# Sixty expert rows weighted on VectorE instead of TensorE in a two-layer sequence trunk

**Profile.** The page is one execution under the profiler, slowest core; times in us unless marked ns, Lnnn a source line. Parts: engine busy times, 40 slices in busy tenths (PEclk is TensorE's granted clock), DMA queues, the critical chain, the costliest instruction groups (busy, mean ns, idle before and its releaser), DMA issues.

```text
span 3651.0 us, 38701 instructions
## 1 busy us (share of the span) xinstructions
PE 3143.0 (86%) x10776; PEld 1772.5 (49%) x10776; DVE 2535.5 (69%) x6594; ACT 1136.8 (31%) x3683; POOL 2275.5 (62%) x2052
## 2 busy tenths in 40 slices
PE   7666779889889979989889979989989987777777
PEld 5555556346345536636355536635635533332332
DVE  3353179988975498896836499897884567777754
ACT  2221223333333333343314333333332322222222
POOL 0000046776777766776757766676777767777776
PEclk9777799999999989999989989999999998999999
DMA  4003279999899999998999999998999989999998
GB/s 164 35 1 99 69 275 389 331 338 334 316 367 401 380 365 385 357 357 289 317 365 389 392 335 388 365 348 291 352 323 398 403 315 397 402 409 408 405 407 356
DMA packets 347957, 1188.01 MB, mean 325 GB/s; under 512 B 34528, under 2 KB 75488, under 8 KB 341984
## 3 DMA queue, kind: packets, MB, share of 16 engines
q0 software_dynamic: 294912, 1073.87, 77.9%
q1 hardware_dynamic: 52832, 111.67, 8.5%
HBM read 1183.31 MB, written 2.10 MB: 325 GB/s over the span
## 4 chain that ended last, share of the span: by engine, by line
PE 25%; DVE 7%; DMA 7%; POOL 7%; issue 4%; ACT 2%; ACTq 0%; DVEq 0%; SPq 0%
PE ps L2188 8%; PE ps L2192 7%; DMA arena<-in_peer_u,arena 6%; POOL arena L2090 4%; POOL arena L2082 3%; DVE arena L2110 2%; PE ps L1553 2%; PE ps L1837 2%; PE ps L400 1%; PE ps L404 1%; DMA arena<-in_w_out 1%; PE ps L1601 0%; PE ps L1739 0%; ACT arena L309 0%; PE ps L1668 0%
## 5 line engine op out<-in xcount | busy, mean ns | idle before, releaser
L2082 POOL DMA_INDIRECT arena<-in_peer_u,arena x1024 | 1132.0, 1105 | 840.5 <-DVE arena L1945 486.3
L2110 DVE SCALAR_TENSOR_TENSOR arena<-arena 128x1024 f32<-128x1024 f32 x1024 | 1251.6, 1223 | 403.1 <-DMA arena<-in_peer_u,arena 341.4
L2090 POOL DMA_INDIRECT arena<-in_peer_v,arena x1024 | 1143.3, 1116 | 518.1 <-PE ps L2192 313.5
L2188 PE MATMUL ps<-arena 128*128 128x512 f32 x2048 | 1129.8, 635 | 225.3 <-ACT arena L2173 172.6
L2192 PE MATMUL ps<-arena 128*128 128x512 f32 x2048 | 1100.7, 620 | 1.0 <-ACT arena L1775 1.0
L2188 PEld LDWEIGHTS ps<-arena 128*128 128x128 f32 x2048 | 375.1, 198 | 609.1 <-ACT arena L2173 295.0
L2192 PEld LDWEIGHTS ps<-arena 128*128 128x128 f32 x2048 | 395.6, 198 | 360.4 <-issue 338.8
L2173 ACT ACTIVATE arena<-arena 128x128 f32<-128x128 f32 x1024 | 391.9, 392 | 448.0 <-DVE arena L2138 236.7
L2161 ACT ACTIVATE arena<-arena 128x4 f32<-128x4 f32 x256 | 75.7, 296 | 661.3 <-DVE arena L2132 660.9
L400 PE MATMUL ps<-arena 128*128 128x256 f32 x896 | 232.8, 388 | 2.4 <-DVE arena L340 1.4
L400 PEld LDWEIGHTS ps<-arena 128*128 128x128 f32 x896 | 171.2, 194 | 100.7 <-issue 83.1
(11 more groups left out here) (351 smaller groups left out, 3378.5 us busy)
## 6 DMA issues: line engine op xcount, KB each, us to landing
arena<-in_w_in SPq DMA_DIRECT2D x36, 1024.0 KB, 8.1
arena<-in_w_out SPq DMA_DIRECT2D x16, 1024.0 KB, 22.0
arena<-in_peer_wq SPq DMA_DIRECT2D x16, 1024.0 KB, 16.5
arena<-in_peer_u,arena POOLq DMA_INDIRECT x1024, 6.8
arena<-in_peer_v,arena POOLq DMA_INDIRECT x1024, 6.7
arena<-in_w_in SPq DMA_DIRECT2D x8, 848.0 KB, 12.5
arena<-in_w_in SPq DMA_DIRECT2D x4, 1120.0 KB, 7.9
arena<-in_w_in SPq DMA_DIRECT2D x4, 1040.0 KB, 6.6
```

The source lines that it names most:

```text
L2082: pool.indirect_dma_start(u[:, g % RING_U, :], None, K.dram["peer_u"], bass.IndirectOffsetOnAxis(idx[:, (g // TILE) % 2, g % TILE:g % TILE ...
L2090: pool.indirect_dma_start(v[:, g % RING_V, :], None, K.dram["peer_v"], bass.IndirectOffsetOnAxis(idx[:, (g // TILE) % 2, g % TILE:g % TILE ...
L2110: nc.vector.scalar_tensor_tensor(u[:, s % RING_U, :], u[:, s % RING_U, :], 1.0, hb[:, (s // TILE) % 2, :], ALU.mult, ALU.mult, accum_out=d ...
L2188: nc.tensor.matmul(K.ps[:, 0, :], diag[:, g % RING_DIAG, :], v[:, g % RING_V, 0:512], start=(g % TILE == 0), stop=(g % TILE == TILE - 1), ...
```

**Starting point.**

| what | value |
|---|---|
| time, median of 3 runs (lowest to highest) | 3645.86 us (3644.85 to 3650.03) |
| the profiled execution: its time, its span | 3652.29 us, 3651.0 us |
| busy: PE, DVE, ACT, POOL | 86%, 69%, 31%, 62% |
| mean granted TensorE clock | 0.935 of full |
| second matmul of a step (L2192), mean of one | 620 ns |
| diagonal on ScalarE (L2173), mean of one | 392 ns |
| HBM over the span | 325 GB/s |
| first and last expert matmul start | 517.2 us, 3645.6 us |

**Reference program.**

```python
def peer_ffn(h, w_query, sub_keys, u_tab, v_tab):
    ...
        gate = jax.nn.softmax(top, axis=-1)
        act = jax.nn.gelu(jnp.einsum("bthkd,btd->bthk", u_tab[eidx], hb).astype(jnp.float32))
        coef = (gate * act).astype(hb.dtype)
        return jnp.einsum("bthk,bthkd->btd", coef, v_tab[eidx])

def reference(x, mem, ...):
    for l in range(DEPTH):
        ...
        x = x + jnp.concatenate([y_a, y_b, y_c, y_d], axis=-1).astype(x.dtype) @ w_out[l]
        x = x + memory_xattn(...)
        x = x + peer_ffn(rms_norm(x, ffn_norm[l]), peer_w_query[l], peer_sub_keys[l], peer_u[l], peer_v[l])
    return x
```

**Patch.** In halves 0, 1 and 2, every eighth row from row 103 on (103, 111, ..., 255: 20 per half, 60 in all; 4 in a half's first tile and 16 in its second) is no longer multiplied by TensorE. ScalarE makes no diagonal for it, and TensorE runs neither matmul. VectorE runs one `scalar_tensor_tensor` of 128x1024 that multiplies the `v` block by its coefficient and adds it to `x` in place. It comes in the same step, after VectorE's coefficient work, eight steps behind the dot product of the same row. A new semaphore `dve_sum` counts these rows; the waits on `v_free` and `diag_done` count the others. The woven order of all other work and the number of steps stay.

```diff
@@ -62,6 +62,26 @@
 
 RING_U, RING_V, RING_DIAG = 6, 8, 4
 AHEAD, LAG_DIAG, LAG_V = 5, 6, 8
+
+
+def on_dve(g):
+
+    half, row = divmod(g, 2 * TILE)
+    return half < 3 and row >= 96 and row % 8 == 7
+
+
+DVE_BEFORE = [0]
+for _g in range(GATHERS):
+    DVE_BEFORE.append(DVE_BEFORE[-1] + on_dve(_g))
+
+
+def dve_sums(n):
+
+    return DVE_BEFORE[n]
+
+
+def pe_sums(n):
+    return n - DVE_BEFORE[n]
 
 
 
@@ -1896,7 +1916,9 @@
             t = tile_of(c)
             if t >= 2:
                 yield E.summed(TILE * (t - 1))
-                act.wait_ge(K.v_free, TILE * (t - 1))
+                act.wait_ge(K.v_free, pe_sums(TILE * (t - 1)))
+                if dve_sums(TILE * (t - 1)):
+                    act.wait_ge(K.dve_sum, dve_sums(TILE * (t - 1)))
             yield a.inc(nc.scalar.activation(hb[:, t % 2, :], y[:, c, :], ACT.Copy), ("h placed", c), n=D)
 
         def finish(n):
@@ -1947,7 +1969,9 @@
             dve.wait_ge(S.act_done, S.mark("act", ("copied", n)))
             if hd == 0 and t >= 2:
                 yield E.summed(TILE * (t - 1))
-                dve.wait_ge(K.v_free, TILE * (t - 1))
+                dve.wait_ge(K.v_free, pe_sums(TILE * (t - 1)))
+                if dve_sums(TILE * (t - 1)):
+                    dve.wait_ge(K.dve_sum, dve_sums(TILE * (t - 1)))
             idx = K.region("idx", 2, P)[:, t % 2, hd * PK:(hd + 1) * PK].bitcast(u32)
             for i in range(2):
                 src = sc[:, n % 2, i, :]
@@ -2085,8 +2109,10 @@
             yield
             g = s - 1
             if 0 <= g < GATHERS:
-                if g >= RING_V:
-                    pool.wait_ge(K.v_free, g - RING_V + 1)
+                if g >= RING_V and on_dve(g - RING_V):
+                    pool.wait_ge(K.dve_sum, dve_sums(g - RING_V + 1))
+                elif g >= RING_V:
+                    pool.wait_ge(K.v_free, pe_sums(g - RING_V + 1))
                 pool.indirect_dma_start(v[:, g % RING_V, :], None, K.dram["peer_v"],
                                         bass.IndirectOffsetOnAxis(idx[:, (g // TILE) % 2, g % TILE:g % TILE + 1], 0)
                                         ).then_inc(K.v_arrived[g % RING_V], 16)
@@ -2095,7 +2121,7 @@
     def vector(self):
         K, nc = self.K, self.K.nc
         dve = nc.vector
-        u, hb, x = K.region("u", RING_U, D), K.region("h", 2, D), K.region("x", NT, D)
+        u, v, hb, x = K.region("u", RING_U, D), K.region("v", RING_V, D), K.region("h", 2, D), K.region("x", NT, D)
         gate = K.region("gate", 2, P)
         dots, sq, xg, z, coef = (K.at(AT["dots"] + 16 * i, 16) for i in range(5))
         for s in range(-AHEAD, GATHERS + LAG_V + 2):
@@ -2112,7 +2138,9 @@
             g = s - LAG_V - 1
             if g >= 0 and g % TILE == TILE - 1:
                 t = g // TILE
-                dve.wait_ge(K.v_free, g + 1)
+                dve.wait_ge(K.v_free, pe_sums(g + 1))
+                if dve_sums(g + 1):
+                    dve.wait_ge(K.dve_sum, dve_sums(g + 1))
                 nc.vector.tensor_tensor(x[:, t % NT, :], x[:, t % NT, :], K.ps[:, 0:2, :].rearrange("p b n -> p (b n)"), ALU.add).then_inc(K.x_done, 1)
                 self.added_n = t + 1
             yield
@@ -2134,8 +2162,20 @@
                     dve.wait_ge(K.sig_done, G + 1)
                     dve.wait_ge(K.xg_done, G + 1)
                     if G >= 4:
-                        dve.wait_ge(K.diag_done, 4 * (G - 3))
+                        dve.wait_ge(K.diag_done, pe_sums(4 * (G - 3)))
+                        if dve_sums(4 * (G - 3)):
+                            dve.wait_ge(K.dve_sum, dve_sums(4 * (G - 3)))
                     nc.vector.tensor_tensor(coef[:, at], xg[:, at], z[:, at], ALU.mult).then_inc(K.coef_done, 1)
+            g = s - LAG_V
+            if 0 <= g < GATHERS and on_dve(g):
+                dve.wait_ge(K.coef_done, g // 4 + 1)
+                dve.wait_ge(K.v_arrived[g % RING_V], 16 * (g // RING_V + 1))
+                if dve_sums(g):
+                    dve.wait_ge(K.dve_sum, dve_sums(g))
+                if g >= TILE:
+                    dve.wait_ge(K.x_done, g // TILE)
+                xt = x[:, (g // TILE) % NT, :]
+                nc.vector.scalar_tensor_tensor(xt, v[:, g % RING_V, :], coef[:, g % 16:g % 16 + 1], xt, ALU.mult, ALU.add).then_inc(K.dve_sum, 1)
             yield
 
     def scalar(self):
@@ -2166,11 +2206,11 @@
                     act.wait_ge(K.sig_steps, 3 * G + 3)
                     nc.scalar.activation(z[:, at], z[:, at], ACT.Exp, scale=-1.0).then_inc(K.sig_done, 1)
             g = s - LAG_DIAG
-            if 0 <= g < GATHERS:
+            if 0 <= g < GATHERS and not on_dve(g):
                 act.wait_ge(K.coef_done, g // 4 + 1)
-                if g >= RING_DIAG:
-                    act.wait_ge(K.v_free, g - RING_DIAG + 1)
-                nc.scalar.activation(diag[:, g % RING_DIAG, :], ident, ACT.Copy, scale=coef[:, g % 16:g % 16 + 1]).then_inc(K.diag_done, 1)
+                if pe_sums(g) >= RING_DIAG:
+                    act.wait_ge(K.v_free, pe_sums(g) - RING_DIAG + 1)
+                nc.scalar.activation(diag[:, pe_sums(g) % RING_DIAG, :], ident, ACT.Copy, scale=coef[:, g % 16:g % 16 + 1]).then_inc(K.diag_done, 1)
             yield
 
     def tensor(self):
@@ -2179,18 +2219,22 @@
         v, diag = K.region("v", RING_V, D), K.region("diag", RING_DIAG, P)
         for s in range(-AHEAD, GATHERS + LAG_V + 2):
             g = s - LAG_V
-            go = 0 <= g < GATHERS
+            go = 0 <= g < GATHERS and not on_dve(g)
+            last = TILE - 1
+            while go and on_dve(g // TILE * TILE + last):
+                last -= 1
             if go:
-                pe.wait_ge(K.diag_done, g + 1)
+                pe.wait_ge(K.diag_done, pe_sums(g) + 1)
                 pe.wait_ge(K.v_arrived[g % RING_V], 16 * (g // RING_V + 1))
                 if g % TILE == 0 and g:
                     pe.wait_ge(K.x_done, g // TILE)
-                nc.tensor.matmul(K.ps[:, 0, :], diag[:, g % RING_DIAG, :], v[:, g % RING_V, 0:512], start=(g % TILE == 0), stop=(g % TILE == TILE - 1),
+                nc.tensor.matmul(K.ps[:, 0, :], diag[:, pe_sums(g) % RING_DIAG, :], v[:, g % RING_V, 0:512], start=(g % TILE == 0), stop=(g % TILE == last),
                                  skip_group_check=True)
             yield
             if go:
-                nc.tensor.matmul(K.ps[:, 1, :], diag[:, g % RING_DIAG, :], v[:, g % RING_V, 512:D], start=(g % TILE == 0), stop=(g % TILE == TILE - 1),
+                nc.tensor.matmul(K.ps[:, 1, :], diag[:, pe_sums(g) % RING_DIAG, :], v[:, g % RING_V, 512:D], start=(g % TILE == 0), stop=(g % TILE == last),
                                  skip_group_check=True).then_inc(K.v_free, 1)
+            if 0 <= g < GATHERS:
                 self.summed_n = g + 1
             self.at = s + 1
             yield
@@ -2347,8 +2391,8 @@
     K.both = lambda a, b: lambda: a() and b()
     K.mix, K.att = Stream(K, "mix"), Stream(K, "att")
     K.experts = Experts(K)
-    K.u_free, K.v_free, K.x_done, K.sq_done, K.xg_done, K.z_made, K.sig_steps, K.sig_done, K.coef_done, K.diag_done = (
-        nc.alloc_semaphore(n) for n in ("u_free", "v_free", "x_done", "sq_done", "xg_done", "z_made", "sig_steps", "sig_done", "coef_done", "diag_done"))
+    K.u_free, K.v_free, K.dve_sum, K.x_done, K.sq_done, K.xg_done, K.z_made, K.sig_steps, K.sig_done, K.coef_done, K.diag_done = (
+        nc.alloc_semaphore(n) for n in ("u_free", "v_free", "dve_sum", "x_done", "sq_done", "xg_done", "z_made", "sig_steps", "sig_done", "coef_done", "diag_done"))
     K.u_arrived = [nc.alloc_semaphore(f"u_arrived{i}") for i in range(RING_U)]
     K.v_arrived = [nc.alloc_semaphore(f"v_arrived{i}") for i in range(RING_V)]
     s = AT["small"]
```

**Predicted.** Gathers were taken to bound the DMA-bound stretches, nearly full TensorE and VectorE the others, some 8 of 15. A gain of 25 us less about 9 us of VectorE delay made 16 us: 3630 us, range 3604 to 3657.

**Effect.** About level: a run takes 0.37% less time than it did.

In one series of 15 runs each, the changed kernel took 3640.41 us (median; 3628.96 to 3648.78) and the kernel before 3653.85 us. The ratio is 0.9963 with a 95% interval of 0.9950 to 0.9976: 0.37% or 13.5 us faster. The first three of the 15 runs of before had a median of 3645.86 us; the ratio is what counts, and 0.9963 of that is 3632.4 us.

What follows compares the result with a forecast made beforehand.

Steps and rivals of the forecast that it cites:

- The price of a row on TensorE: Two matmuls of 635 and 620 ns off TensorE for each of 60 rows, 75 us in all.
- The bound of 40 us: In some 8 of 15 stretches of 100 us, not DMA-bound: four moved rows each, 5 us, if TensorE alone set the pace.
- TensorE's term: In the stretches that TensorE leads, from about step 96 of the first three halves: 25 us gained.
- VectorE's term: In about half of the stretches not DMA-bound, VectorE over 85% full, rows pay up to 1.22 us: about 9 us delay.
- In the DMA-bound stretches neither matters.: Where DMA is saturated, gathers set the pace and VectorE has room: relief and added operation change nothing.
- The gain from stretches that TensorE leads: Where TensorE is nearly full and DMA is not, fewer matmuls gain 25 us; VectorE's delay of about 9 us leaves 16.
- The way to the other side: Where VectorE is at 91 to 96, it sets the pace: 16 rows x 1.22 us, 20 us slower, 3666 us; slower 0.20.

**Why the prediction was right, and where it wasn't.**

The forecast was 3630 us against 3645.86 us, 16 us faster, from two opposed terms: 25 us gained on TensorE less 9 us lost on VectorE. The measured change was 13.5 us (ratio 0.9963, interval 0.9950 to 0.9976), faster as forecast. Both terms exist, and they oppose each other as it said. The price of a row on TensorE and the cost on VectorE were too small, and the place of the gain was wrong; that the net came out near is in part luck.

**The main cause.** Taking 60 rows off TensorE is worth 30 us: with them gone from TensorE and ScalarE, and VectorE adding next to nothing for them, the kernel had a ratio of 0.9917. With ScalarE's diagonals kept and only the matmuls gone it was 0.9905, so the relief comes with the matmuls, and nothing clear of the noise comes from ScalarE. VectorE's 60 operations give much of it back: added on top of an unchanged TensorE and ScalarE, they made the kernel 20 us slower (1.0054). What is left is the measured gain, and it lies in the second half of the moved rows: rows 183 to 255 alone gave 20 us (0.9946), rows 103 to 175 alone lost 6 us (1.0016).

**The price of a row on TensorE, forecast at 635 + 620 ns, 75 us for 60.** This misread the page. Its counts are records, and a matmul leaves two (2048 for 1024 steps), so a row costs twice that: 2.18 us by the busy time of the two groups, 1.72 us where rows run back to back at full clock, 103 to 131 us for 60. The bound of 40 us for the stretches that aren't DMA-bound, 32 rows at 1.25 us, would have been 55 to 70 us.

**TensorE's term, forecast at 25 us.** Measured 30 us (22 to 38 us), so 25 us lies within. But the cut from the bound to 25 us was a judgement and no sum, and it made up for a price of half the size. The relief is worth 23 to 29% of the time that the rows take on TensorE: the engine isn't alone on the path.

**VectorE's term, forecast at 9 us.** This is the step whose size missed most: 20 us (12 to 27 us) where the operations were only put on, 17 us (8 to 26 us) between the kernel with the rows taken away and the changed one. The 9 us, too, were a judgement: delay in half of the stretches that aren't DMA-bound. In the early rows, with the early matmuls gone, the operation costs about 24 us for 30 (1.0016 with it, 0.9951 without), 0.8 us of its 1.28 us each; VectorE is 82% busy there over the three halves. In the late rows VectorE is at 57% in all, and the traces show no cost on a relieved TensorE (751.4 us without the operation, 750.9 us with it). On an unrelieved one the trace shows 7.5 us there, so room on VectorE alone doesn't make it free.

**"In the DMA-bound stretches neither matters."** The relief of TensorE does matter there: steps 176 to 256 of the three halves took 772.8 us before, 750.9 us after the change and 751.4 us with the rows only taken away, though the DMA engines stand at about 1 in most of that part. A mean over a stretch hid its stops. At the end of half 0 VectorE waited 8.9 us behind ScalarE, and ScalarE behind the query matmuls of the next half; after the change VectorE's stop there was 4.3 us. With only the late rows moved it was still 7.0 us, though that kernel gained 20 us, so by which waits the relief comes through is open in the main.

**The gain from stretches that TensorE leads.** The relief was there, 18 us for the early rows taken away alone (0.9951), as the forecast had it. But in the change as made VectorE's operation ate all of it, so the early rows, which the forecast counted on, ended 6 us slower. The forecast's net came out near the measured one because errors cancelled: half the price of a row on TensorE, too little cost early, and no gain where the late rows brought it.

**The way to the other side, 20 us slower.** It had 16 operations pay their full 1.22 us in the stretches where VectorE is fullest, 20 us. The run that only put the 60 operations on was 20 us slower, but by another sum: the early part of half 0, where VectorE is at 90%, took 6.3 us more in its trace, the late parts of the three halves 7.5 us. The number agrees by chance. Its other half, that TensorE's room stays unused, is refuted by the 30 us of the run that took the rows away.

The Trainium skill, Perfetto Trace Analysis, section Optimization Strategy, says that the most contended engine can change over a kernel's time and that the gaps should be looked for within the regime of interest. The trace shows such regimes: in half 0 VectorE went from 90% to 56% busy between the early and late rows and the DMA engines from 0.92 to 1.02, with TensorE at 92% in both, and the same 30-row move, over three halves, lost 6 us in the one and won 20 us in the other.

**What to carry to other kernels.**

When work moves from one full engine to another, price the taking away and the putting on separately, and by stretch: here the same operation cost 0.8 of its 1.28 us in the early rows and nothing measurable in the late ones. The receiving engine's busy share tells the two apart (82% and 57%), but not the halves among themselves (3.3, 7.0 and 10.4 us at 90%, 72% and 84%). Before pricing an operation by a page's mean, compare its count with how often the program runs it: here each matmul had two records. A stretch in which the DMA engines look saturated can still gain from another engine, so try the taking away there too before calling it bound. And a sum that lands near the result proves little about its terms; two runs that make half of the change each do.

**What the runs showed of the hardware.**

- An fp32 matmul of 128x512 with its 128x128 weights leaves two records in the profile, 0.43 us apart at full clock where matmuls follow each other (0.86 us from one matmul to the next, 635 and 620 ns as the mean of a record).
- The inserted operation took longer than the dot product of the same shape: 1280 against 1223 ns, with a coefficient per partition as its scalar where the dot product has a constant, and without the dot product's accumulated output; which of the two makes the difference wasn't separated. By the Trainium skill, VectorE: DVE Perf Modes, section on the fixed extra latency of SBUF operands, an fp32 `tensor_tensor` of N elements takes (N+151)/0.96 ns, an estimate of 1224 ns for 1024; the dot product agrees, and the inserted operation lies 56 ns above it. Cut to 8 columns it still took 222 ns.
- A relieved TensorE can fall in clock. In half 0 its idle time before one mixer step grew from 0.77 to 3.27 us, the granted clock went from 1.00 to 0.60 and 0.55 in the two stretches of 4 us that followed, and 16 small matmuls took 3.65 instead of 2.00 us. Of the two levels, 2.4 and 1.2 GHz, most of those 8 us were thus at the lower. The Trainium skill, TensorE: Matmul & The Clock Gate, Part 1, has it that the throttled state is the default and activity releases it; the trace agrees in that the fall came behind the idle time. Over the whole kernel the mean granted clock fell as well, by the median of the runs: 0.937 before and 0.937 with VectorE's operations only put on, 0.928 with the rows taken away, 0.927 in the changed kernel. The kernel with the rows taken away was 30 us faster in spite of it; what the lower clock costs wasn't isolated.
